# Differential attention on one core: weights turned after the second scores through three ring banks, and rotary partners fetched by DMA

## The chip, the cores and the metric

The kernel runs on one core of a Trainium2 chip. The metric is the device time of one execution in microseconds (us), lower is better. PE is TensorE, ACT is ScalarE, DVE is VectorE, POOL is GpSimd, SP is SyncE, whose only work here is to issue DMAs.

## What is computed

Two layers of a hybrid diffusion backbone over 1,024 latent and 128 context tokens of width 1,024. Each layer has a gated linear recurrence (branch A), differential attention (branch B), Fourier mixing (branch C), gated projections that merge the three, and an output projection. Float32 accuracy is needed, so a weight and an activation are each split into a high and a low part and multiplied three times. The change is in branch B:

```python
q_b = rms_norm(qb.reshape(B, T, H_B, 2, DH_B), qn_g)
k_b = rms_norm(kb.reshape(B, T, H_B, 2, DH_B), kn_g)
...
    q_b = axial_rope(q_b, rope)          # latent tokens only
    k_all = jnp.concatenate([axial_rope(k_b, rope), ctx[0]], axis=1)
...
    s = jnp.einsum('bqhmd,bkhmd->bhmqk', q_blk, k)
    p = jax.nn.softmax(s, axis=-1)
    w = p[:, :, 0] - lam * p[:, :, 1]
    return jnp.einsum('bhqk,bkhe->bqhe', w, v)
```

There are 4 heads (h = 0 to 3) of two maps (m = 0, 1). The rotary step needs, for each feature x1, its partner x2 sixteen features away: x1 cos - x2 sin and x1 sin + x2 cos.

## The kernel before

It is written by hand, engine by engine, with semaphores. The order on each engine is the order of the code.

**Weights.** SP loads 128x1024 blocks of the projection weights in the order of the list `ORDER` into two slots of `w_raw`. POOL splits each into `w_hi` and `w_lo` (two slots too) and counts up `w_split`. SP issues the load of block n when block n-2 is split, and POOL splits block n-2 when PE has finished all three tiles of block n-4. A tile (`tile`) is 24 matmuls that fill one bank of PSUM with 384 tokens of 128 output features. The tiles go round banks 0 to 2, and wait on `tile_free` of the bank until ACT has read what was there.

**Attention.** `attention(l, h)` walks nine positions (pos 0 to 8), each one block of 128 queries. Position 1 is the context block, which has 128 keys in place of 1,152. At each position PE computes first scores (`scores(pos, 0)`) in banks 3 to 5, then one tile of the next head's q, k, v or of this head's gate z as a filler (`FIRST_GAP`), then second scores (`scores(pos, 1)`) in the same banks. DVE takes the maximum (`greatest`), ACT the exponential (`exponentials`), and PE may write the next scores only when the exponential has been read (`b_exp`). DVE forms the weights from both (`weights`, semaphore `b_w`). PE transposes the weights of the position before (`transposed`, three groups of three) into a ring of banks 6 and 7, ACT copies them to `b_wt` (`weights_read`), and PE multiplies them with the values (`values`). Positions 0, 1 and 8 hold a second filler tile (`SECOND_GAP`).

**The next head's q and k** are prepared meanwhile. PE sums their squares (`head_sums`), ACT makes the reciprocal root (`head_rstd`), DVE scales (`normed`, at position 3 for q and 5 for k), PE multiplies with a permutation matrix (`rotated`, two matmuls of 512 columns) to bring each partner to its feature, and DVE adds the sine part (`turned`, at position 4 for q and 6 for k). `turned` stands on DVE between `greatest(pos, 0)` and `greatest(pos, 1)`. At the head's end ACT and DVE split q and k into high and low parts (`high_parts`, `low_parts`). The values are transposed by `values_turned` and copied by `read_values`. `output_sums` adds up the squares of the output of the head before.

Of the kernel before, what the change touches and what calls it, by code (L numbers as in the profile page):

```python
# [26 lines left out]
P = 128  # L27
# [7 lines left out]
HEADS = 4  # L35
# [12 lines left out]
IDENT, ONES, HEAD_ONES, ROT = range(4)  # L48
# [22 lines left out]
def weight_order():  # L71

    order = []
    a_block = lambda h, j: (("A", h, j), False, h * 5 + j)
    qkv = lambda h: [(("B", h, j), False, 20 + 3 * h + j) for j in range(3)]
    order += [a_block(0, j) for j in range(4)]
# [12 lines left out]
    return order  # L89
# [12 lines left out]
FIRST_GAP = (("q", 0), ("q", 2), ("k", 1), ("k", 2), ("v", 0), ("v", 1), ("v", 2), ("z", 0), ("z", 1))  # L102
SECOND_GAP = {0: ("q", 1), 1: ("k", 0), 8: ("z", 2)}
RING = 34


def mixer_kernel(nc, x_in, w_full, w_half, ada_first, ada_late, cond_rows, params, squares, masks, rope, dft_t, dft_c,
# [12 lines left out]
    off_m = off_c + 4 * 512 + (MASKS + 1) * P  # L120
# [14 lines left out]
    sq_c = at("sq_c", [P, 4, P], F32, off_c)  # L135
    mask = at("mask", [P, MASKS + 1, P], U8, off_c + 4 * 512)
# [17 lines left out]
    ident, ones, head_ones, rot_m = (sq_c[:, i, :] for i in range(4))  # L154
# [90 lines left out]
    with ctx:  # L245
        ps = ctx.enter_context(nc.psum_tensor("ps", [P, 8, 512], F32))

        def sem(name):
# [24 lines left out]
        b_raw_s, b_rs_s, b_qn_s, b_qk, b_vt_s, b_vtok, b_cache_k, b_cache_v, b_kv_out, b_hi, b_lo = (  # L273
            sem(n) for n in ("b_squares", "b_rstd", "b_normed", "b_qk",
                             "b_vt", "b_vtok", "b_cache_k", "b_cache_v", "b_kv_out", "b_hi", "b_lo"))
# [33 lines left out]
        seats = {}  # L309

# [35 lines left out]
        def _(pe):  # L346
            def take(*key):

                bank, nth = len(seats) % NT, len(seats) // NT
                seats[key] = bank, nth + 1  # L350
                if nth:
                    pe.wait_ge(tile_free[bank], nth)
                return bank

# [7 lines left out]
            def tile(l, name, t, kt=KD, hi=h_hi, lo=h_lo):  # L362
# [4 lines left out]
                bank = take(l, name, t)  # L367
# [60 lines left out]
            def recurrence(l, h):  # L428
                a = l * HEADS + h
                last = h + 1 == HEADS  # L430
                for i, (kind, lev, g) in enumerate(units):
# [49 lines left out]
                    if g == 2:  # L481
# [3 lines left out]
                        if last and point == "ub":  # L485
                            head_sums(l, 0, 1)
                            rotated(l, 0, 0)
                        for name, t in a_gap(h, point):
                            tile(l, name, t)
                        if last and point == "ub":  # L490
                            rotated(l, 0, 1)

            def head_sums(l, h, m):

                for t in range(NT):
                    pe.wait_ge(b_raw_s, (l * HEADS + h) * 6 + (3 * m + t + 1))
                    bank = take(l, "sum", h, m, t)
                    pe.matmul(ps[:, bank, 0:TILE], head_ones, (b_kt if m else b_qt)[:, cols_of(t)],  # L498
                              start=True, stop=True).then_inc(tile_done[bank], 1)

            def rotated(l, h, m):

                pe.wait_ge(b_qn_s, (l * HEADS + h) * 2 + (m + 1))
                for i in range(2):
                    bank = take(l, "rot", h, m, i)
                    pe.matmul(ps[:, bank, :], rot_m, (b_kn if m else b_qn)[:, i * 512:(i + 1) * 512],  # L506
                              start=True, stop=True).then_inc(tile_done[bank], 1)

            def values_turned(l, h):

                pe.wait_ge(b_vt_s, l * HEADS + h + 1)
                for g in range(3):
                    bank = take(l, "vt", h, g)
# [3 lines left out]
                    mm.then_inc(tile_done[bank], 1)  # L517

            def output_sums(l, h):

                for t in range(NT):
                    if t == 0:
                        pe.wait_ge(b_os_s, (l * HEADS + h) * CH + CH)
                    bank = take(l, "osum", h, t)
                    pe.matmul(ps[:, bank, 0:TILE], ones, b_os[:, cols_of(t)],
                              start=True, stop=True).then_inc(tile_done[bank], 1)

            def attention(l, h):
                a = l * HEADS + h
                ring = a * RING  # L530
# [15 lines left out]
                def transposed(pos, g):  # L546
                    nonlocal ring
                    i = BLOCKS[pos]
                    if g == 0:
                        pe.wait_ge(b_w, a * CH + (pos + 1))  # L550
                    if ring > 1:
                        pe.wait_ge(b_ev, ring - 1)
                    for c in range(1 if i == CTX else 3):
                        kt = 3 * g + c
                        mm = pe.transpose(ps[:, 6 + ring % 2, c * P:(c + 1) * P],  # L555
                                          b_e0[pos % 2][:, kt * P:(kt + 1) * P], ident)
                    mm.then_inc(b_tr, 1)
                    ring += 1

                def values(pos):  # L560
                    nonlocal ring
                    i = BLOCKS[pos]
                    if pos == 0:
                        pe.wait_ge(b_vtok, a * 3 + 3)
                        pe.wait_ge(b_cache_v, 16 * a + 16)
                    pe.wait_ge(b_ev, ring)
                    for kt in range(1 if i == CTX else CH):
                        mm = pe.matmul(ps[:, 6 + ring % 2, 0:P], b_v[:, CH if i == CTX else kt, :], b_wt[:, kt, :],  # L568
                                       start=(kt == 0), stop=(kt == CH - 1 or i == CTX))
                    mm.then_inc(b_tr, 1)  # L570
                    ring += 1

                for pos in range(CH):
                    before = 0 if pos == 0 else 1 if BLOCKS[pos - 1] == CTX else 3
                    scores(pos, 0)
                    if pos == 0 and h == 0:
                        values_turned(l, 0)
                    what, t = FIRST_GAP[pos]
                    tile(l, gap_block(h, what), t)
                    if pos == 0 and h:  # L580
                        output_sums(l, h - 1)
                    if before:
                        transposed(pos - 1, 0)
                    if before == 3:
                        transposed(pos - 1, 1)
                    scores(pos, 1)
                    if before == 3:
                        transposed(pos - 1, 2)
                    if pos in SECOND_GAP:
                        what, t = SECOND_GAP[pos]  # L590
                        tile(l, gap_block(h, what), t)
                    if h + 1 < HEADS:
                        if pos == 2:
                            head_sums(l, h + 1, 0)
                        if pos == 3:
                            rotated(l, h + 1, 0)
                        if pos == 4:
                            head_sums(l, h + 1, 1)
                        if pos == 5:
                            rotated(l, h + 1, 1)  # L600
                    if before:
                        values(pos - 1)
                for g in range(3):
                    transposed(CH - 1, g)
                values(CH - 1)
                if h + 1 < HEADS:
                    values_turned(l, h + 1)
                assert ring == (a + 1) * RING

            def fourier(l, g):  # L610
                g1 = l * HEADS + g
                if g == 0:
                    pe.wait_ge(c_tab, l * 32 + 32)
                    pe.wait_ge(b_ev, (l + 1) * HEADS * RING)
# [28 lines left out]
            for l in range(DEPTH):  # L643
# [9 lines left out]
                else:  # L653
                    for b in range(5):
                        pe.wait_ge(a_free[b], DEPTH * HEADS * uses[b])
                    pe.wait_ge(c_out, l * HEADS * 3)
                for h in range(HEADS):
                    attention(l, h)

                tile(l, ("C", 3), 0)  # L660
                output_sums(l, HEADS - 1)
                tile(l, ("C", 3), 1)
                tile(l, ("C", 3), 2)
# [55 lines left out]
        def _(act):  # L719
# [237 lines left out]
            def read_tile(l, h, what, t):  # L957
# [11 lines left out]
                elif what == "v":  # L969
                    ins = act.activation(b_vts[h >= 0][:, cols_of(t)], src, ACT.Copy)\  # L970
# [10 lines left out]

            def head_rstd(l, h, m):
                for t in range(NT):
                    act.wait_ge(*done(l, "sum", h, m, t))
                    act.activation((b_kt if m else b_qt)[:, cols_of(t)], seen(l, "sum", h, m, t), ACT.Ln,
                                   bias=epsc[:, 0:1], scale=1.0 / DH_B).then_inc(free(l, "sum", h, m, t), 1)
                    act.drain()
                    act.activation((b_kt if m else b_qt)[:, cols_of(t)], (b_kt if m else b_qt)[:, cols_of(t)],
                                   ACT.Exp, scale=-0.5).then_inc(b_rs_s, 1)
# [12 lines left out]
            def read_values(l, h):  # L1002

                for g in range(3):
                    act.wait_ge(*done(l, "vt", h, g))
                    src = seen(l, "vt", h, g).rearrange("p (c t) -> p c t", c=3)
# [6 lines left out]
                    act.sem_inc(free(l, "vt", h, g), 1)  # L1013
                    act.sem_inc(b_vtok, 1)

            def output_rstd(l, h):
                for t in range(NT):
                    act.wait_ge(*done(l, "osum", h, t))
                    act.activation(b_os[:, cols_of(t)], seen(l, "osum", h, t), ACT.Ln,
                                   bias=epsc[:, 0:1], scale=1.0 / P).then_inc(free(l, "osum", h, t), 1)  # L1020
# [13 lines left out]
            def attention(l, h):  # L1034
                a = l * HEADS + h
                ring = a * RING
# [14 lines left out]
                def weights_read(pos, g):  # L1051
                    nonlocal ring
                    k = 1 if BLOCKS[pos] == CTX else 3
                    act.wait_ge(b_tr, ring + 1)
                    act.activation(b_wt[:, 3 * g:3 * g + k, :],  # L1055
                                   ps[:, 6 + ring % 2, 0:k * P].rearrange("p (c t) -> p c t", c=k),
# [853 lines left out]
```

## Time and profile before

| | |
|---|---|
| median of 3 runs | 3161.82 us (3160.09 to 3166.55) |
| time of the profiled execution | 3163.95 us |
| its span, first to last instruction | 3161.9 us |
| PE busy | 3043.5 us, 96% |
| DVE busy | 1440.4 us, 46% |
| ACT busy | 1069.6 us, 34% |
| POOL busy | 698.7 us, 22% |
| attention, head 0 of layer 0 | about 494 to 607 us |
| head 1, head 2, head 3 | to 716, to 825, to 930 us |

Times inside the trace count from the start of the span. In a chain row, an x after a name counts the instructions. A projection tile shows there as `L358 x24`, weights times values as `L568`, transposes of weights as `L555`, scores as `L542` and `L543`, the permutation as `L506`.

### The profile page before, as it was taken

Reading aid. Unit: us, or ns where it says so; the run is one execution under the profiler, and the core shown is the slowest. Engines: PE = TensorE matmul, PEld = TensorE weight load, DVE = VectorE, ACT = ScalarE, POOL = GpSimd, SP = SyncE. Lnnn points to the kernel's source line nnn. Section 1 sums busy time; section 2 is a strip of 40 time slices with the busy share of each in tenths; the row PEclk is TensorE's granted clock in tenths of the full one; section 3 lists DMA queues with packets and bytes.
Section 4 is the critical chain, followed back from the end, with each engine's and each line's share of the span. In section 5 each row is a group of like instructions: output and inputs, shape, how many; then the busy total and the mean of one; then the engine's idle time right before and its main releaser. Section 6 shows DMA issues by size and latency. Waiting matters only on the chain.

```text
span 3161.9 us, 43735 instructions
## 1 busy us (share of the span) xinstructions
PE 3043.5 (96%) x18336; PEld 2941.6 (93%) x18336; DVE 1440.4 (46%) x1920; ACT 1069.6 (34%) x2036; POOL 698.7 (22%) x404
## 2 busy tenths in 40 slices
PE   7999999999999999999979999999999999999999
PEld 3999988898899999999969999888988999999999
DVE  4655674666542102266247655655655420112331
ACT  5244345656542101111043334456555430101010
POOL 1211111111111233333322111111111122333332
PEclk9999999999999999999999999999999999999999
DMA  5111111000011112154211011100000101212232
GB/s 208 39 31 38 38 49 33 24 23 30 31 71 32 34 42 76 44 160 160 85 44 34 31 38 39 45 31 32 24 30 29 71 28 41 71 47 77 74 111 73
DMA packets 54675, 175.23 MB, mean 55 GB/s; under 512 B 5968, under 2 KB 13136, under 8 KB 52688
## 3 DMA queue, kind: packets, MB, share of 16 engines
q1 hardware_dynamic: 28800, 92.29, 9.6%
q10 hardware_dynamic: 25680, 80.15, 6.9%
q8 instruction: 145, 2.38, 0.3%
q14 instruction: 50, 0.41, 0.0%
HBM read 151.45 MB, written 20.97 MB: 55 GB/s over the span
## 4 chain that ended last, share of the span: by engine, by line
PE 88%; DVE 4%; ACT 3%; ACTq 2%; issue 1%; DVEq 1%; DMA 0%
PE ps L358 66%; PE ps L460 4%; PE ps L568 4%; PE ps L542 2%; PE ps L543 2%; PE ps L555 2%; DVE stat L1603 1%; PE ps L626 1%; PE ps L506 1%; DVE b_qs L1583 1%; PE ps L498 1%; PE ps L628 1%; DVEq L1584 1%; ACT b_eb L1048 1%; PE ps L476 1%
## 5 line engine op out<-in xcount | busy, mean ns | idle before, releaser
L358 PE MATMUL ps<-h_hi,w_hi 128*128 128x384 f32 x3648 | 1242.8, 341 | 35.8 <-DVE h_lo L1396 14.7
L358 PE MATMUL ps<-h_hi,w_lo 128*128 128x384 f32 x3648 | 1226.5, 336 | 0.0
L358 PE MATMUL ps<-h_lo,w_hi 128*128 128x384 f32 x3648 | 1226.2, 336 | 0.0
L712 POOL CAST w_hi<-w_raw 128x1024 fp32r<-128x1024 f32 x200 | 203.4, 1017 | 2421.7 <-PE ps L358 2386.1
L358 PEld LDWEIGHTS ps<-h_hi,w_hi 128*128 128x128 f32 x3648 | 690.8, 189 | 42.6 <-issue 41.4
L358 PEld LDWEIGHTS ps<-h_hi,w_lo 128*128 128x128 f32 x3648 | 691.0, 189 | 1.0 <-issue 0.5
L358 PEld LDWEIGHTS ps<-h_lo,w_hi 128*128 128x128 f32 x3648 | 690.0, 189 | 0.0
L714 POOL TENSOR_TENSOR w_lo<-w_raw,w_hi 128x1024 fp32r<-128x1024 f32 x200 | 495.0, 2475 | 16.0
L1178 ACT ACTIVATE m_g<-ps 128x384 f32<-128x384 f32 x144 | 70.7, 492 | 757.3 <-PE ps L358 735.1
L1603 DVE TENSOR_REDUCE stat<-ps 128x1 f32<-128x1152 f32 (+1 forms) x144 | 177.9, 1235 | 240.7 <-PE ps L543 240.7
L1719 DVE TENSOR_TENSOR m_p<-ps,m_g 128x384 f32<-128x384 f32 x96 | 53.5, 558 | 373.9 <-PE ps L358 373.9
L358 PE MATMUL ps<-y_lo,w_hi 128*128 128x384 f32 x576 | 192.4, 334 | 0.0
L358 PE MATMUL ps<-y_hi,w_hi 128*128 128x384 f32 x576 | 192.4, 334 | 0.0
L358 PE MATMUL ps<-y_hi,w_lo 128*128 128x384 f32 x576 | 192.4, 334 | 0.0
L568 PEld LDWEIGHTS ps<-b_wt,b_v 128*128 128x128 f32 x1168 | 138.9, 192 | 33.5 <-ACT b_wt L1055 24.5
L568 PE MATMUL ps<-b_wt,b_v 128*128 128x128 f32 x1168 | 145.1, 277 | 17.4 <-ACT b_wt L1055 17.4
L542 PE MATMUL ps<-b_kh,b_qs 128*128 128x384 f32 (+1 forms) x400 | 146.6, 366 | 13.8 <-ACT b_eb L1048 9.0
L1719 DVE TENSOR_TENSOR X<-ps,m_g 128x384 f32<-128x384 f32 x48 | 26.8, 558 | 257.5 <-PE ps L358 257.5
L543 PE MATMUL ps<-b_kl,b_qs 128*128 128x384 f32 (+1 forms) x400 | 134.6, 337 | 0.0
L460 PE MATMUL ps<-a_q,a_km 128*128 128x128 f32 x1008 | 132.8, 286 | 0.0
L460 PEld LDWEIGHTS ps<-a_q,a_km 128*128 128x128 f32 x1008 | 127.6, 192 | 2.6 <-ACT a_km L859 1.1
L1048 ACT ACTIVATE b_ea<-ps,stat 128x1152 f32<-128x1152 f32 (+1 forms) x72 | 81.3, 1129 | 143.8 <-DVE stat L1603 143.7
(235 smaller groups left out, 3612.9 us busy)
## 6 DMA issues: line engine op xcount, KB each, us to landing
w_raw<-in_w_full SPq DMA_DIRECT2D x152, 512.0 KB, 3.5
ada_late<-in_ada_late ACTq DMA_DIRECT2D x32, 512.0 KB, 3.6
w_raw<-in_w_half SPq DMA_DIRECT2D x48, 256.0 KB, 2.6
ada_group<-in_ada_first ACTq DMA_DIRECT2D x8, 1024.0 KB, 16.2
X<-in_x_t ACTq DMA_DIRECT2D x8, 576.0 KB, 16.7
y_keep<-a_y ACTq DMA_DIRECT2D x8, 576.0 KB, 3.1
y_keep<-b_z ACTq DMA_DIRECT2D x8, 576.0 KB, 2.8
X<-y_keep ACTq DMA_DIRECT2D x2, 2304.0 KB, 12.0
```

The lines of the kernel that those rows point to most:

```text
L358: mm = pe.matmul(ps[:, bank, 0:TILE], w[:, slot, k, :], r[:, k, cols_of(t)], start=(k == 0 and i == 0), stop=(k == kt - 1 and i == 2))
L460: mm = pe.matmul(o, a_km[lev % 2][:, cs], both_ways(a_q2, c, 1 << lev), start=True, stop=True)
L542: pe.matmul(o, b_qs[:, m, i * P:(i + 1) * P], b_kh[:, m, ks], start=True, stop=False)
L543: mm = pe.matmul(o, b_qs[:, m, i * P:(i + 1) * P], b_kl[:, m, ks], start=False, stop=True)
L555: mm = pe.transpose(ps[:, 6 + ring % 2, c * P:(c + 1) * P], b_e0[pos % 2][:, kt * P:(kt + 1) * P], ident)
L568: mm = pe.matmul(ps[:, 6 + ring % 2, 0:P], b_v[:, CH if i == CTX else kt, :], b_wt[:, kt, :], start=(kt == 0), stop=(kt == CH - 1 or i == ...
L712: pool.tensor_copy(w_hi[:, slot, 0:kt, :], raw).then_inc(w_hi_done, 1)
L714: pool.tensor_tensor(w_lo[:, slot, 0:kt, :], raw, w_hi[:, slot, 0:kt, :].bitcast(F32), ALU.subtract).then_inc(w_split, 1)
L1048: act.activation(dst, src, ACT.Exp, bias=stat[:, pos % 3, m:m + 1], accum_out=stat[:, pos % 3, 2 + m:3 + m]).then_inc(b_exp, 1)
L1178: act.activation(m_g[:, t, :], seen(l, ("G", br, j), t), ACT.Sigmoid)\
L1603: dve.tensor_reduce(stat[:, pos % 3, m:m + 1], src, AX.X if ctx_block else AX.XY, ALU.max, negate=True).then_inc(b_max, 1)
L1719: dve.tensor_tensor(dst, seen(l, name, t), m_g[:, t, :], ALU.mult).then_inc(free(l, name, t), 1)
```

## The change

1. **Ring.** Weights, turned values and output sums use one ring of three banks, `RING = (2, 6, 7)`. In attention the filler tiles and head sums keep banks 0 and 1 only (`banks=2`).
2. **Order on PE.** All three groups of transposes stand after the second scores, followed at once by the values product, which waits for the copy of each group apart. `values_turned` of the next head moves behind that head's first scores.
3. **Fillers.** The gate z comes ahead of v, in the tiles and in `ORDER`. The second filler of position 1 moves to position 2. Head sums are spread over positions 1 to 4.
4. **Rotary partners.** The features of q and k are laid out so that a partner is 32 partitions away. The permutation matmuls are gone; SP copies four slices of 32 partitions from `b_qn` to `b_qt` (`b_kn` to `b_kt`) by DMA, and `turned` reads those. The copies are issued in the weight loop, after the load at a fixed place.

```diff
-FIRST_GAP = (("q", 0), ("q", 2), ("k", 1), ("k", 2), ("v", 0), ("v", 1), ("v", 2), ("z", 0), ("z", 1))
-SECOND_GAP = {0: ("q", 1), 1: ("k", 0), 8: ("z", 2)}
-RING = 34
+FIRST_GAP = (("q", 0), ("q", 2), ("k", 0), ("k", 2), ("z", 0), ("z", 1), ("z", 2), ("v", 0), ("v", 1))
+SECOND_GAP = {0: ("q", 1), 2: ("k", 1), 8: ("v", 2)}
+HEAD_SUMS = {1: ((0, 0), (0, 1)), 2: ((0, 2),), 3: ((1, 0), (1, 1)), 4: ((1, 2),)}
+RING = (2, 6, 7)
...
-        order += qkv(h + 1) if h + 1 < HEADS else [(("C", g), False, 52 + g) for g in range(3)]
-        order += [(("ZB", h), False, 32 + h)]
+        order += after(h + 1)[:2] + [(("ZB", h), False, 32 + h)] + after(h + 1)[2:]
...
+            def rotate(l, h, m):
+                src, dst = (b_kn, b_kt) if m else (b_qn, b_qt)
+                sp.wait_ge(b_qn_s, (l * HEADS + h) * 2 + (m + 1))
+                for r in range(0, P, 32):
+                    sp.dma_start(dst[r:r + 32, 0:T_LAT], src[r ^ 32:(r ^ 32) + 32, 0:T_LAT]).then_inc(b_rot[m], 16)
...
                         sp.dma_start(w_raw[:, n % 2, :], w_full[l, index]).then_inc(w_loaded[n % 2], 16)
+                    for h in range(HEADS):
+                        for m in range(2):
+                            if i == place[0, ("B", h, 1 + m)] + 3:
+                                rotate(l, h, m)
...
             def turned(l, h, m):
                 rs, dst = (b_kt, b_k) if m else (b_qt, b_q)
-                for i in range(2):
-                    cs = slice(i * 512, (i + 1) * 512)
-                    dve.wait_ge(*done(l, "rot", h, m, i))
-                    dve.tensor_tensor(rs[:, cs], ps[:, seat(l, "rot", h, m, i), :], b_rope[:, 1, cs],
-                                      ALU.mult).then_inc(free(l, "rot", h, m, i), 1)
+                dve.wait_ge(b_rot[m], (l * HEADS + h + 1) * 64)
+                dve.tensor_tensor(rs[:, 0:T_LAT], rs[:, 0:T_LAT], b_rope[:, 1, :], ALU.mult)
...
                 for pos in range(CH):
-                    before = 0 if pos == 0 else 1 if BLOCKS[pos - 1] == CTX else 3
                     scores(pos, 0)
-                    if pos == 0 and h == 0:
-                        values_turned(l, 0)
+                    if pos == 0:
+                        values_turned(l, h)
                     what, t = FIRST_GAP[pos]
-                    tile(l, gap_block(h, what), t)
+                    tile(l, gap_block(h, what), t, banks=2)
                     if pos == 0 and h:
                         output_sums(l, h - 1)
-                    if before:
-                        transposed(pos - 1, 0)
-                    if before == 3:
-                        transposed(pos - 1, 1)
                     scores(pos, 1)
-                    if before == 3:
-                        transposed(pos - 1, 2)
+                    if pos:
+                        transposed(pos - 1)
+                        values(pos - 1)
...
-                if h + 1 < HEADS:
-                    values_turned(l, h + 1)
```

The next piece is SP's queue before, from its start. All rows are loads of weight blocks.

```order
L698 DMA w_raw<-in_w_full 128x1024 [waits x_in7]
L698 DMA w_raw<-in_w_full 128x1024
L698 DMA w_raw<-in_w_full 128x1024 [waits w_split] x43
L696 DMA w_raw<-in_w_half 128x512 [waits w_split]
L698 DMA w_raw<-in_w_full 128x1024 [waits w_split]
```

The same queue now. The rows on `b_qt` and `b_kt` are the partner copies of head 0 and then of head 1.

```order
L699 DMA w_raw<-in_w_full 128x1024 [waits w_split] x23
L689 DMA b_qt<-b_qn 32x1024 [waits b_normed]
L689 DMA b_qt<-b_qn 32x1024 x3
L699 DMA w_raw<-in_w_full 128x1024 [waits w_split]
L689 DMA b_kt<-b_kn 32x1024 [waits b_normed]
L689 DMA b_kt<-b_kn 32x1024 x3
L699 DMA w_raw<-in_w_full 128x1024 [waits w_split] x2
L689 DMA b_qt<-b_qn 32x1024 [waits b_normed]
L689 DMA b_qt<-b_qn 32x1024 x3
L699 DMA w_raw<-in_w_full 128x1024 [waits w_split] x2
```

Each group of four copies is queued behind a weight load, which itself waits for a split. Head 1's k copies stand behind the load of block 29, the gate weights ZB of head 1.

DVE at position 6 of head 0, before: the first maximum, `turned` for k from PSUM, and the second maximum.

```order
L1603 TENSOR_REDUCE stat<-ps 128x1 [waits b_scores]
L1571 TENSOR_TENSOR b_kt<-ps,b_rope 128x512 [waits tile_done2]
L1571 TENSOR_TENSOR b_kt<-ps,b_rope 128x512 [waits tile_done0]
L1574 TENSOR_TENSOR b_k<-b_k,b_kt 128x1024
L1603 TENSOR_REDUCE stat<-ps 128x1 [waits b_scores]
```

The same place now.

```order
L1596 TENSOR_REDUCE stat<-ps 128x1 [waits b_scores]
L1565 TENSOR_TENSOR b_kt<-b_kt,b_rope 128x1024 [waits b_rotated_k]
L1567 TENSOR_TENSOR b_k<-b_k,b_kt 128x1024
L1596 TENSOR_REDUCE stat<-ps 128x1 [waits b_scores]
L1602 RECIPROCAL stat<-stat 128x2 [waits b_exp]
```

The place between the two maxima is kept, and what it waits for is a DMA in place of PE.

PE at position 3 of head 0, from the last matmul of the second scores to the next first scores, before.

```order
L543 MATMUL ps<-b_kl,b_qs 128x384
L555 MATMUL ps<-sq_c,b_ea_97 128x128 [waits b_ring_free]
L555 MATMUL ps<-sq_c,b_ea_97 128x128 x2
L506 MATMUL ps<-b_qn,sq_c 128x512 [waits tile_free1,b_normed]
L506 MATMUL ps<-b_qn,sq_c 128x512 [waits tile_free2]
L568 MATMUL ps<-b_wt,b_v 128x128 [waits b_ring_free]
L568 MATMUL ps<-b_wt,b_v 128x128 x8
L542 MATMUL ps<-b_kh,b_qs 128x384 [waits b_exp]
```

And now.

```order
L565 MATMUL ps<-sq_c,b_ea_97 128x128 [waits b_ring_free]
L565 MATMUL ps<-sq_c,b_ea_97 128x128 x2
L578 MATMUL ps<-b_wt,b_v 128x128 [waits b_ring_free]
L578 MATMUL ps<-b_wt,b_v 128x128 x2
L578 MATMUL ps<-b_wt,b_v 128x128 [waits b_ring_free]
L578 MATMUL ps<-b_wt,b_v 128x128 x2
L578 MATMUL ps<-b_wt,b_v 128x128 [waits b_ring_free]
L578 MATMUL ps<-b_wt,b_v 128x128 x2
L515 MATMUL ps<-b_kt,sq_c 128x384 [waits tile_free1,b_squares]
L515 MATMUL ps<-b_kt,sq_c 128x384 [waits tile_free0,b_squares]
L554 MATMUL ps<-b_kh,b_qs 128x384 [waits b_exp]
```

The permutation is gone, the values product waits three times for a third of its input, and two of k's head sums stand where the permutation was.

## Rows read from the trace of the kernel before

**Rows 1.** The page: busy time, and the chain that ended last by engine
```profile
PE 3043.5 (96%) x18336; PEld 2941.6 (93%) x18336; DVE 1440.4 (46%) x1920; ACT 1069.6 (34%) x2036; POOL 698.7 (22%) x404
...
PE 88%; DVE 4%; ACT 3%; ACTq 2%; issue 1%; DVEq 1%; DMA 0%
```

**Rows 2.** PE's waits: for whom, us in total, times, longest
```profile
PE ps L568 <- ACT b_wt L1055: 17.4, 30, 0.6
...
PE ps L555 <- ACT b_wt L1055: 11.6, 8, 2.2
```

**Rows 3.** The chain, positions 5 to 8 of head 0: start, us, what
```profile
557.85 4.16 PE ps L358 x24
...
564.05 1.72 PE ps L506 x4
...
568.82 4.16 PE ps L358 x24
...
575.05 0.50 ACT b_wt L1055
...
575.59 2.27 PE ps L568 x18
...
578.93 4.17 PE ps L358 x24
...
589.05 4.17 PE ps L358 x24
```

**Rows 4.** DVE in order of time, position 6 of head 0
```profile
569.03 1.35 DVE L1603 TENSOR_REDUCE stat<-ps 128x1 f32<-128x1152 f32 x1
570.30 1.28 DVE L1571 TENSOR_TENSOR b_kt<-ps,b_rope 128x512 f32<-128x512 f32 x2
571.67 1.23 DVE L1574 TENSOR_TENSOR b_k<-b_k,b_kt 128x1024 f32<-128x1024 f32 x1
574.72 1.36 DVE L1603 TENSOR_REDUCE stat<-ps 128x1 f32<-128x1152 f32 x1 [1.82 <-PE ps L543]
...
577.46 0.17 DVE L1609 RECIPROCAL stat<-stat 128x2 f32<-128x2 f32 x1 [1.38 <-ACT b_eb L1048]
...
578.66 1.42 DVE L1614 SCALAR_TENSOR_TENSOR b_ea<-b_eb,stat,b_ea 128x1152 f32<-128x1152 f32 x1
580.00 1.35 DVE L1603 TENSOR_REDUCE stat<-ps 128x1 f32<-128x1152 f32 x1
```

**Rows 5.** ACT in order of time, the exponential of position 6
```profile
576.11 1.22 ACT L1048 ACTIVATE b_eb<-ps,stat 128x1152 f32<-128x1152 f32 x1 [0.58 <-DVE stat L1603]
```

**Rows 6.** POOL in order of time, the split after position 6's tile
```profile
573.12 1.04 POOL L712 CAST w_hi<-w_raw 128x1024 fp32r<-128x1024 f32 x1 [28.94 <-PE ps L358]
574.24 2.36 POOL L714 TENSOR_TENSOR w_lo<-w_raw,w_hi 128x1024 fp32r<-128x1024 f32 x1
```

**Rows 7.** SP in order of time, the load that this split releases
```profile
576.62 0.33 SPq L698 DMA_DIRECT2D w_raw<-in_w_full  x1
```

**Rows 8.** DMA issues: count, KB each, median us to landing
```profile
w_raw<-in_w_full SPq DMA_DIRECT2D x152, 512.0 KB, 3.5
...
out_state_new<-a_fin ACTq DMA_DIRECT2D x8, 128.0 KB, 1.7
...
out_k_new<-b_kn ACTq DMA_DIRECT2D x8, 64.0 KB, 1.6
```

**Rows 9.** PE in order of time, with the idle time before: heads 0 and 3
```profile
500.49 0.66 PE L358 MATMUL ps<-h_hi,w_hi 128*128 128x384 f32 x1 [3.22 <-ACTq L1012]
...
860.29 0.44 PE L542 MATMUL ps<-b_kh,b_qs 128*128 128x384 f32 x1 [2.57 <-ACT b_eb L1048]
```

**Rows 10.** The chain: the tiles that follow those two waits
```profile
500.49 6.97 PE ps L358 x24
...
861.95 5.38 PE ps L358 x24
```

**Rows 11.** Stretches: us, busy of PE, PEld, DVE, ACT, POOL, granted clock, DMA, GB/s
```profile
500.40:506.20 5.80, 5.71 (x18) 5.74 (x19) 3.20 (x3) 1.04 (x3) 0.00 (x0) 0.51 0.00 0
```

**Rows 12.** DVE in order of time, low parts at the end of head 0
```profile
602.58 3.42 DVE L1583 TENSOR_TENSOR b_qs<-b_q,b_qs 64x1152 fp32r<-64x1152 f32 x1
...
608.43 1.35 DVE L1583 TENSOR_TENSOR b_qs<-b_q,b_qs 64x1152 fp32r<-64x1152 f32 x1
```

More of the change, by code:

```diff
@@ L45 @@
 KEYS = T
-IDENT, ONES, HEAD_ONES, ROT = range(4)
+IDENT, ONES, HEAD_ONES = range(3)
+SQUARES = 3
 MASKS = 5
@@ L75, in weight_order @@
     qkv = lambda h: [(("B", h, j), False, 20 + 3 * h + j) for j in range(3)]
+    after = lambda h: qkv(h) if h < HEADS else [(("C", g), False, 52 + g) for g in range(3)]
     order += [a_block(0, j) for j in range(4)]
@@ L152, in mixer_kernel @@
     SPACE = nc.sbuf_usable_end - off_s
-    ident, ones, head_ones, rot_m = (sq_c[:, i, :] for i in range(4))
+    ident, ones, head_ones = (sq_c[:, i, :] for i in range(SQUARES))
     off_b = off_s + EXT
@@ L346, in _, with take, ring_take @@
         def _(pe):
[L347 to L352, printed above, removed]
-                return bank
+            def take(*key, banks=NT):
+                bank = next(b for b in latest if b < banks)
+                latest.remove(bank)
+                latest.append(bank)
+                if uses_of[bank]:
+                    pe.wait_ge(tile_free[bank], uses_of[bank])
+                uses_of[bank] += 1
+                seats[key] = bank, uses_of[bank]
+                return bank
+            def ring_take(*key):
+                n = len(rings)
+                rings[key] = n
+                if n >= len(RING):
+                    pe.wait_ge(b_ev, n - len(RING) + 1)
+                return ring_of(*key)
             def product(slot, bank, t, k, kt, hi, lo):
@@ L360, in product, with tile @@
                 return mm
-            def tile(l, name, t, kt=KD, hi=h_hi, lo=h_lo):
+            def tile(l, name, t, kt=KD, hi=h_hi, lo=h_lo, banks=NT):
                 n = place[l, name]
@@ L366, in tile @@
                     pe.wait_ge(w_split, n + 2)
-                bank = take(l, name, t)
+                bank = take(l, name, t, banks=banks)
                 for k in range(kt):
@@ L486, in recurrence, with head_sum @@
                             head_sums(l, 0, 1)
-                            rotated(l, 0, 0)
                         for name, t in a_gap(h, point):
                             tile(l, name, t)
-                        if last and point == "ub":
-                            rotated(l, 0, 1)
+            def head_sum(l, h, m, t, banks=NT):
+                pe.wait_ge(b_raw_s, (l * HEADS + h) * 6 + (3 * m + t + 1))
+                bank = take(l, "sum", h, m, t, banks=banks)
+                pe.matmul(ps[:, bank, 0:TILE], head_ones, (b_kt if m else b_qt)[:, cols_of(t)],
+                          start=True, stop=True).then_inc(tile_done[bank], 1)
             def head_sums(l, h, m):
                 for t in range(NT):
[L496 to L503, printed above, removed]
-                for i in range(2):
-                    bank = take(l, "rot", h, m, i)
-                    pe.matmul(ps[:, bank, :], rot_m, (b_kn if m else b_qn)[:, i * 512:(i + 1) * 512],
-                              start=True, stop=True).then_inc(tile_done[bank], 1)
+                    head_sum(l, h, m, t)
             def values_turned(l, h):
@@ L512, in values_turned @@
                 for g in range(3):
-                    bank = take(l, "vt", h, g)
+                    bank = ring_take(l, "vt", h, g)
                     for c in range(3 * g, 3 * g + 3):
@@ L523, in output_sums @@
                         pe.wait_ge(b_os_s, (l * HEADS + h) * CH + CH)
-                    bank = take(l, "osum", h, t)
+                    bank = ring_take(l, "osum", h, t)
                     pe.matmul(ps[:, bank, 0:TILE], ones, b_os[:, cols_of(t)],
-                              start=True, stop=True).then_inc(tile_done[bank], 1)
+                              start=True, stop=True).then_inc(b_tr, 1)
             def attention(l, h):
                 a = l * HEADS + h
-                ring = a * RING
                 def scores(pos, m):
@@ L544, in scores, with transposed @@
                     mm.then_inc(b_sc, 1)
-                def transposed(pos, g):
-                    nonlocal ring
+                def transposed(pos):
                     i = BLOCKS[pos]
[L549 to L558, printed above, removed]
+                    pe.wait_ge(b_w, a * CH + (pos + 1))
+                    for g in range(1 if i == CTX else 3):
+                        bank = ring_take(l, "T", h, pos, g)
+                        for c in range(1 if i == CTX else 3):
+                            kt = 3 * g + c
+                            mm = pe.transpose(ps[:, bank, c * P:(c + 1) * P],
+                                              b_e0[pos % 2][:, kt * P:(kt + 1) * P], ident)
+                        mm.then_inc(b_tr, 1)
@@ L590, in attention @@
                         what, t = SECOND_GAP[pos]
-                        tile(l, gap_block(h, what), t)
+                        tile(l, gap_block(h, what), t, banks=2)
                     if h + 1 < HEADS:
[L593 to L604, printed above, removed]
+                        for m, t in HEAD_SUMS.get(pos, ()):
+                            head_sum(l, h + 1, m, t, banks=2)
+                transposed(CH - 1)
                 values(CH - 1)
-                if h + 1 < HEADS:
-                    values_turned(l, h + 1)
-                assert ring == (a + 1) * RING
             def fourier(l, g):
@@ L1035, in attention @@
                 a = l * HEADS + h
-                ring = a * RING
                 def exponentials(pos, m):
@@ L1087, in attention @@
                         act.wait_ge(y_out, 16 * (l * 8 + 4))
-                    for g in range(before):
-                        weights_read(pos - 1, g)
+                    if pos:
+                        weights_read(pos - 1)
                     exponentials(pos, 1)
-                    if pos in SECOND_GAP and pos < 8:
-                        read_tile(l, h, *SECOND_GAP[pos])
                     if h + 1 < HEADS:
```

148 lines of the change are left out of this document (73 added, 75 removed).

## Prediction, made before the changed kernel ran

> **What bounds the kernel now.** I read the page first. PE is busy 96% of the span and holds 88% of the chain that ended last [rows 1], so a microsecond off PE's work is a microsecond of time wherever nothing else takes over. Next, PE's waits, for what else is to be had: they are short, and the two largest in attention are for ACT's copies of turned weights, 17.4 us in 30 waits and 11.6 us in 8 [rows 2]. Then the chain through positions 5 to 8 of head 0, to see what a position costs. Counted from filler tile to filler tile, position 5 with its permutation takes 10.97 us (568.82 - 557.85), and positions 6 and 7 without one take 10.11 and 10.12 us [rows 3]. Last, DVE and ACT there, because each position also has a serial loop: maximum, exponential, weights, next maximum [rows 4, 5].
>
> **What the change takes away.**
> - Permutation matmuls: 1.72 us for a pair [rows 3], twice a head, 8 heads: 16 x 1.72 = 27.5 us.
> - The wait before the values product. At position 6 the copy of the last third runs 575.05 to 575.55 and the product starts at 575.59, after transposes that ended about 575.0 [rows 3]: 0.58 us. With all three groups together only the last third can still wait, and the first two are copied while PE turns the next. The new floor of a position is then PE's 9.3 us (tile 4.16, scores 2 x 1.05, transposes 1.0, values 2.0), or the loop: second scores' maximum 1.36, exponential about 1.3 with its read, weights 2.55 (577.46 to the maximum at 580.00), maximum 1.35, exponential 1.3, and 1.2 for the scores between [rows 4, 5], 9.1 us, plus some 0.25 because the exponential now stands behind the third copy, and semaphores. I take 9.65 against 10.12, 0.47 us saved at 22 positions (two in each of heads 0 to 2, five in head 3, two layers): 10.3 us.
> - The same wait in the last block of each head: 8 x 0.6 = 4.8 us.
> - Head 0's first tile waits 3.22 us for its bank, which the turned values held [rows 9], and then runs 6.97 us in place of 4.16 [rows 3, 10] at a granted clock of 0.51 [rows 11], the lower level of 1.2 GHz. In a ring of their own the values no longer block it: (3.2 + 2.8) x 2 layers = 12 us.
> - Head 3, position 2: 2.57 us of waiting for an exponential [rows 9], then a tile of 5.38 us [rows 10]. The tile that moves to position 2 covers that wait: (2.6 + 1.2 + 0.3 for slow scores) x 2 = 8.2 us.
>
> **What it costs in small.** With the permutations gone, positions 3 to 5 lose the cover of their copies: about 0.3 us each, 18 positions, 5.5 us. In heads 1 to 3 the output sums now stand in the ring behind the turned values, whose copies come only after the first exponential: 0.5 us x 6 = 3 us. The head's boundary I leave alone: first scores still wait for the low parts on DVE, where one operation takes 3.42 us beside a split and 1.35 us without [rows 12], and the split moves with the tiles. Gain so far: 27.5 + 10.3 + 4.8 + 12 + 8.2 - 5.5 - 3 = 54.3 us. Bounds: 40 (positions stay at 9.9, head 0 keeps half of its wait) and 66 (positions reach 9.3).
>
> **What it costs in large: k's partners are issued too late.** In the list of blocks, k's copies for the next head stand behind the load of the block six places after that head's q (the rows on SP show it). This load waits for the split of the block two before it, and that split waits for the last tile of the block two before that, which is this head's gate z. Its last tile is the filler of position 6. At that same position DVE must have the copies before it may take the second maximum. So a chain starts when the filler of position 6 ends. Counted from the start of that tile:
> - POOL begins the split at 4.30 (573.12 - 568.82) [rows 3, 6] and ends at 7.78. SP issues the load at 7.80 [rows 7], then four copies at 0.33 us each.
> - The copies land at 7.8 + x, and no row shows a copy within SBUF. Lower end: the last copy is issued 1.3 us after the load and takes 1.7 us as the 128 KB store does, x = 3.0. Upper end: 512 KB take 3.5 us against 1.6 us for 64 KB, so 1.9 us of that is data [rows 8]; the copies are another 512 KB behind the load, x = 5.4. They share a queue and its engines, so I take x = 5.0: 12.8.
> - DVE: two operations of 1.23 us, 15.4. Maximum 1.36, 16.8. Exponential 1.3, 18.2 [rows 4, 5]. Next first scores 1.05, and the next tile starts at 19.25 instead of 9.65.
>
> PE has only second scores, transposes and values to do in that time, so it stands idle for 9.6 us (7.6 to 10). After a 3.2 us idle the tile lost 2.8 us to the lower clock, after 2.6 us it lost 1.2 [rows 9, 10]; I add 2.5 us (1.2 to 2.8). The q copies stand behind an earlier load, are issued at position 3 and needed at 4, so they are hidden; so are head 0's, which come during the recurrence. The stall happens for heads 0, 1 and 2 of both layers: 6 x (9.6 + 2.5) = 72.6 us, bounds 6 x 8.8 = 53 and 6 x 12.8 = 77. Nothing else queues badly behind it: the load is wanted a whole head later, and ACT, which waits for the second maximum, has only work that PE needs afterwards.
>
> The Trainium skill, "DMA: Bandwidth & Descriptors", section "Queues, rings and completion order", says that each DMA engine takes the descriptors of a queue in ring order. By it the copies start only when the load's are taken and x is near 5, by the single store's row it would be 3.0: 57.6 us or 45.6 us of idle time over six heads. Its section "Anatomy of one DMA" fits, for the GpSimd queue, 2.0 us plus bytes over 436 GB/s; for load and copies together that is an estimate of 4.4 us, 54 us over six heads.
>
> **The sum.** 3163.95 (the profiled execution, span 3161.9 plus 2) - 54.3 + 72.6 = 3182.3 us. The median shown is 2.1 us under that execution, so I predict 3180.
>
> **Rivals.**
> - *Late k partners* (forecast), 3180, chance 0.70. For it: every link is a semaphore in the code and each duration a row.
> - *The partners are in time*, as when the load of that block is let go earlier than I read: 3162 - 54 = 3108, faster, chance 0.10. It decides if k's copies land less than some 3 us after the filler of position 6 ends; against it, the split alone takes 3.5 us [rows 6].
> - *The stall is there but is nearly paid back*: x = 3, no clock loss, positions at 9.3: 3162 - 66 + 46 = 3142, and mixtures up to 3160, faster or same. Chance 0.12. The store of 128 KB speaks for it; the slow tiles [rows 10] speak against it.
> - *Copies within SBUF are slow*, or two filler banks make tiles wait for ACT where three did not: at x = 10 the stall grows by 5 us, 30 us over six, 3210. Chance 0.08. For it, each copy touches 32 partitions only; against it, the queue's data rate in the rows.
>
> **Numbers.** A measurement of this kernel can tell some 0.2% (6.3 us) from no change. The range reaches from the paid-back case to the slow copies, 3142 to 3212. The forecast's own range is 3162 - 66 + 53 = 3149 to 3162 - 40 + 77 = 3199. Faster 0.20 (second rival, most of the third), same 0.10 (the rest of it and the forecast's low end), slower 0.70.
>
> **What would show it.** Right: no `L506`; in each of heads 0 to 2 one PE wait of 7 to 10 us before the first scores of position 7, released by the exponential, which waited for the maximum, which stood behind DVE's wait for a DMA; k's four copies some 8 to 9.5 us after the start of position 6's tile, just behind a `w_raw` load; a granted clock of 0.5 behind it; plain positions at 9.5 to 9.8 us; head 0's first tile 4.2 us long with no wait. Wrong: copies of k already landed when position 6 begins, plain positions still at 10.1, or DVE's wait for the DMA under 3 us.

## The result, and the profile after

| | before | changed |
|---|---|---|
| median | 3162.48 us (4 runs) | 3195.93 us (4 runs, 3193.82 to 3198.13) |
| ratio | | 1.0104, 95% interval 1.0092 to 1.0117 |
| span of the profiled execution | 3161.9 us | 3191.8 us |
| PE busy | 3043.5 us | 3022.4 us |

The changed kernel is 33.5 us slower, 1%, which is clear of the noise. The forecast was 3180 us, slower, with a range of 3142 to 3212. The page after, as in [rows 1]: busy time, and the chain by engine.

```profile
PE 3022.4 (95%) x18272; PEld 2936.7 (92%) x18272; DVE 1425.4 (45%) x1904; ACT 1066.5 (33%) x2036; POOL 688.2 (22%) x404
...
PE 87%; ACT 4%; DVE 3%; ACTq 2%; issue 1%; DMA 1%; POOL 1%; DVEq 1%; SPq 0%; POOLq 0%
```

PE is busy for 21 us less, yet the span is 30 us longer: PE lost work and gained idle time. POOL, SP and DMA have come into the chain, which none of them but a trace of DMA was in before. PE's waits after, as in [rows 2] (for whom, us in total, times, longest):

```profile
PE ps L554 <- ACT b_eb L1058: 68.9, 6, 11.9
PE ps L578 <- ACT b_wt L1065: 18.6, 22, 2.4
...
PE ps L538 <- ACTq L1025: 4.8, 6, 1.1
PE ps L528 <- ACT b_o L1073: 4.1, 6, 0.7
```

The first row is new: a wait of 11.5 us on average (11.0 to 11.9) that occurs six times, once in each head that prepares a next one. The chain of head 0 through position 6, where [rows 3 to 7] were taken (start, us, what):

```profile
558.09 4.18 PE ps L379 x24
...
562.40 1.05 POOL w_hi L717
...
563.52 2.37 POOL w_lo L719
...
565.90 0.33 SPq L699
...
566.28 0.51 SPq L689
...
566.83 0.59 SPq L689
...
567.47 0.59 SPq L689
...
568.10 4.95 DMA b_kt<-b_kn
...
573.07 1.22 DVE b_kt L1565
...
574.37 1.23 DVE b_k L1567
...
575.68 1.37 DVE stat L1596
...
577.08 0.36 ACT b_eb L1058
...
578.44 0.69 PE ps L554
```

Read it from the top: the gate tile ends, POOL splits the block after next, SP may issue a load and then the four copies, the last copy lands, DVE does the sine part and only then the maximum, ACT the exponential, and PE may write scores. Each piece is released by the one above it. PE's row there, and DVE's wait for the copies, with the idle time before each:

```profile
578.44 0.69 PE L554 MATMUL ps<-b_kh,b_qs 128*128 128x384 f32 x1 [11.89 <-ACT b_eb L1058]
```

```profile
573.07 1.22 DVE L1565 TENSOR_TENSOR b_kt<-b_kt,b_rope 128x1024 f32<-128x1024 f32 x1 [12.55 <-DMA b_kt<-b_kn]
```

The clock behind it, as in [rows 11] (us, busy of the five engines, granted clock, DMA share, GB/s):

```profile
578.40:585.00 6.60, 6.56 (x30) 6.56 (x31) 3.74 (x5) 1.63 (x4) 0.00 (x0) 0.77 0.01 2
585.00:590.00 5.00, 4.98 (x39) 4.74 (x38) 2.08 (x4) 3.30 (x8) 0.00 (x0) 1.00 0.00 0
```

PE, idle for 11.89 us before 578.44, works for part of the next 6.6 us at the lower level of 1.2 GHz, and is back at 2.4 GHz in the stretch after. The part is the six score matmuls above all: the granted clock is 0.50 from 578.40 to 580.70.

### The profile page after: what moved, and what is told of

It is laid out like the page before. It is cut to its first block, busy times and chain, and to the rows that moved or that the text cites. A ratio compares the mean times of both kernels' runs of the same rounds, so it can differ in the third digit from the quotient of the medians.

```text
span 3191.8 us, 43695 instructions
## 1 busy us (share of the span) xinstructions
PE 3022.4 (95%) x18272; PEld 2936.7 (92%) x18272; DVE 1425.4 (45%) x1904; ACT 1066.5 (33%) x2036; POOL 688.2 (22%) x404
## 4 chain that ended last, share of the span: by engine, by line
PE 87%; ACT 4%; DVE 3%; ACTq 2%; issue 1%; DMA 1%; POOL 1%; DVEq 1%; SPq 0%; POOLq 0%
PE ps L379 66%; PE ps L481 4%; PE ps L578 4%; PE ps L554 2%; PE ps L555 2%; PE ps L565 1%; PE ps L515 1%; PE ps L618 1%; DMA b_kt<-b_kn 1%; PE ps L620 1%; DVE stat L1596 1%; DVE b_kl L1574 1%; PE ps L497 1%; PE ps L629 1%; PE ps L479 1%
## 5 line engine op out<-in xcount | busy, mean ns | idle before, releaser
L1712 DVE TENSOR_TENSOR m_p<-ps,m_g 128x384 f32<-128x384 f32 x96 | 53.5, 557 | 375.2 <-PE ps L379 375.2
L554 PE MATMUL ps<-b_kh,b_qs 128*128 128x384 f32 (+1 forms) x400 | 148.6, 372 | 74.0 <-ACT b_eb L1058 68.9
L554 PEld LDWEIGHTS ps<-b_kh,b_qs 128*128 128x128 f32 x400 | 77.9, 195 | 79.7 <-ACT b_eb L1058 70.0
```

The source lines that it names most:

```text
L554: pe.matmul(o, b_qs[:, m, i * P:(i + 1) * P], b_kh[:, m, ks], start=True, stop=False)
L1712: dve.tensor_tensor(dst, seen(l, name, t), m_g[:, t, :], ALU.mult).then_inc(free(l, name, t), 1)
```

## The experiments

Twelve kernels ran. Eight (e1 to e4, p1, p2, q1, q2) ask where the time went, and four (b1, b2, c1, c2) ask whether more can be had. The kernel before ran beside each group, with medians of 3161.8 to 3164.6 us.

**e1, k's copies one load earlier.**

```diff
-                            if i == place[0, ("B", h, 1 + m)] + 3:
+                            if i == place[0, ("B", h, 1 + m)] + 3 - m:
```

> Only k's partner copies move, to behind the load one place earlier in the block list, which is let go after the last k tile of position 3 instead of the last z tile of position 6. Late-copies theory: the three PE waits of 11.6 to 11.9 us per layer vanish with their slow clock, 6 x (11.8 + 1.9) = 82 us, so 3196 - 82 = 3114 us, 48 us under the kernel before. Rival 1, the waits are owed to the shorter cover or the two filler banks: within 10 us of 3196. Rival 2, the wait only moves, since SP now stands at k's semaphore and weight loads come late: a PE wait for a split of several us shows, and the time stays over 3150.

Measured 3111.43 us, ratio to the kernel before 0.984 (0.9823 to 0.9856). None of the six long waits is left. SP issues head 1's k copies at position 5 (SP in order of time):

```profile
535.80 0.33 SPq L699 DMA_DIRECT2D w_raw<-in_w_full  x1
552.08 2.41 SPq L689 DMA_DIRECT2D b_kt<-b_kn  x4
566.65 28.43 SPq L699 DMA_DIRECT2D w_raw<-in_w_full  x2
```

The copies go at 552.08 where they went at 566.28. The next load goes at 566.65, when its split lets it, so SP's stand at k's semaphore held up no load. A move of one place in SP's queue is worth 84.5 us: 68.9 us of waits, and 15.6 us beyond them, 2.6 us a time. Most of these 15.6 us are slower work on PE. e1 runs the same 18272 matmuls in 3008.8 us of busy time, the changed kernel in 3022.4:

```profile
PE 3008.8 (97%) x18272; PEld 2923.2 (94%) x18272; DVE 1425.3 (46%) x1904; ACT 1066.5 (34%) x2036; POOL 690.1 (22%) x404
```

In layer 0, PE's busy time around each stall is 1.7 to 3.0 us longer than at the same place of e1, at a granted clock of 0.84 to 0.88 against 1.00. Behind head 1's the clock is lower once more at the start of head 2 (0.95 over 37 us, 1.4 us of PE's time). The first rival (shorter cover, two filler banks), at 3186 us or more, is out by 75 us.

**e2, DVE takes the sine part of k at position 7.** The copies stay late.

```diff
-                        if pos == 6:
+                        if pos == 7:
                             turned(l, h + 1, 1)
```

> The copies stay where they are; DVE takes the sine part of k one position later (7 in place of 6). Late-copies theory: in the changed kernel the copies land 15.0 us after position 6's tile began; DVE reaches the new place at about 12.3 and the second maximum of position 7 is wanted at about 15.2, so some 2 us of the wait are left per head: 3114 + 6 x 2 = 3126 us (3114 to 3135). Rival, another wait takes over: over 3160.

Measured 3131.67 us, 0.990 (0.9885 to 0.9915). DVE's wait for the copies falls from 78.3 to 21.8 us over its 8 places, the longest 3.3 us, and PE's waits there are 1.7 to 2.6 us in the heads of layer 0. The wait is thus a matter of when the copies land against where DVE's queue wants them. Moving either end cures it, this one not wholly.

**e3, v ahead of z again.** The edits: `order += after(h + 1) + [(("ZB", h), False, 32 + h)]`, `FIRST_GAP` with v at positions 4 to 6 and z at 7 and 8, and z's last tile at position 8.

> The changed kernel with its old filler order: v ahead of z, in the tiles and in the block list. The place 'three blocks behind k' is then a load that is released by the last k tile of position 3, as in e1, without touching SP's code. Late-copies theory: no wait at position 7, 3114 us +- 6. Rival, that it is the copies as such (DMA in place of PE) and not the order of z and v that costs: within 10 us of 3196.

Measured 3111.42 us, 0.9837 (0.9823 to 0.9852), not to be told from e1. The SP code is untouched, so copies by DMA are not late in themselves. The expectation names the place wrongly. The code counts k's copies from the next head's v block, three places behind it (`place[0, ("B", h, 1 + m)] + 3` with m = 1), not from k. With v ahead of z this is five places behind that head's q, and the load there is let go after the last k tile, at position 3. With z ahead, v and the copies with it move one place down, to a load that is let go after z's last tile, at position 6. e3 thus puts the copies where e1 puts them (552.58 in its trace, 552.08 in e1's). The loss came from two edits of the same change together: the copies' place was counted from v, and v was moved.

**e4, k's copies just ahead of the load.** `rotate(l, h, 1)` stands between SP's wait for the split and the load.

> k's four copies are issued just before the weight load at the same place, not just behind it. In the changed kernel they land 7.15 us after SP is let go: 0.37 for the load's issue, 1.8 for three copies' issues, 4.95 to land the last. The q copies, with no load ahead, land in 2.3 us. Theory that the 512 KB load ahead in the queue costs about 2.6 us: x = 4.2 us, 2.9 us less wait per head, 3196 - 17 = 3179 us. Rival, that k's copies are slow for another reason (all four together): only 0.4 us per head, 3193 us.

Measured 3179.9 us, 1.0056 (1.0041 to 1.0071). The same chain there:

```profile
563.74 2.37 POOL w_lo L721
566.12 0.51 SPq L689
566.67 0.59 SPq L689
567.30 0.59 SPq L689
567.94 2.33 DMA b_kt<-b_kn
570.29 1.23 DVE b_kt L1567
```

The last copy lands 2.33 us after its issue here, against 4.95 us with 512 KB of weights ahead of it. Over the six heads it is 2.33 to 2.35 us against 3.90 to 4.95. From SP's release to landing it is 4.2 us against 7.15 (6.2 to 7.15 over six). PE's six waits are 8.9 us each, against 11.0 to 11.9. The Trainium skill's "DMA: Bandwidth & Descriptors", section "Queues, rings and completion order", has each DMA engine take a queue's descriptors in order. The trace agrees, with 1.6 to 2.6 us for the load ahead. The run also gives a dose: 15.4 us less waiting over the six stalls (68.9 to 53.5) made 16.0 us less time. So the wait counts in full, and the loss beyond it was nearly the same for both lengths: 15.0 us over e1 here, 15.6 in the changed kernel.

**p1, the permutation on PE again.** e1 with `rotated` at positions 3 and 5, in the two filler banks.

> e1 with the partners by a permutation on PE again (positions 3 and 5), so that of the change only ring, order and fillers are left. If a permutation costs what its matmuls take (16 x 1.72 = 27.5 us) it gives 3111 + 27.5 = 3139 us, a little less where it covers a copy of weights (3133 to 3141); then ring, order and fillers alone are worth 22 to 29 us. Rival, that ring and order are worth nothing by themselves: 3162 us.

Measured 3178.96 us, 1.0056 (1.0041 to 1.0071), 68 us over e1 where 27.5 were expected. PE's waits show why, and the tile behind one of them in the chain (start, us, what):

```profile
PE ps L379 <- DVE b_qt L1577: 12.8, 6, 2.1
...
PE ps L379 <- DVE b_kt L1577: 12.3, 6, 2.0
```

```profile
544.71 5.97 PE ps L379 x24
```

The products fill both filler banks, and DVE reads them only a position later, behind that position's first maximum. The next tile waits 2.1 us for its bank, 25.1 us in 12 times. Behind q's products it then runs 5.97 us where 4.16 is its time at full clock, and behind k's 4.46. This run says nothing clean of the order alone. It shows that two filler banks and a permutation on PE don't go together.

**q1, spare matmuls.** e1 plus two 512-column products at positions 3 and 5 that hold no bank:

```diff
+            def spare(l):
+                bank = next(b for b in latest if b < 2)
+                pe.wait_ge(tile_free[bank], uses_of[bank])
+                for i in range(2):
+                    pe.matmul(ps[:, bank, :], head_ones, b_rope[:, 1, i * 512:(i + 1) * 512],
+                              start=True, stop=True)
...
+                        if pos in (3, 5):
+                            spare(l)
```

> e1 plus the permutation's matmuls as spare work: at positions 3 and 5 of heads 0 to 2 PE does two 512-column products of the rotary table, in a filler bank that is free and with a result that nobody reads. No bank is held and nothing waits. If PE's time in such a pair (1.72 us) comes out in full: 3111 + 12 x 1.72 = 3132 us (3129 to 3134), and what p1 lost beyond that (3179) is the wait for filler banks that DVE had still to read. If p1's loss was PE's work itself: over 3150. If PE has slack there: under 3120.

Measured 3133.35 us, 0.9905 (0.989 to 0.992). 21.9 us over e1 in 12 pairs is 1.83 us a pair: the 1.72 us of [rows 3] come out in full. PE is the bound there. For p1's 16 pairs this makes 29 us, its waits for banks are 25.1, and 12 tiles slowed as above make an estimated 13, together 67 of its 67.5 us: what p1 lost beyond the matmuls was the banks.

**p2, partners by DMA in the kernel before, nothing else.** The `rotate` code, b_rot waits, the feature layout and the one SBUF product in `turned`; `rotated` goes.

> The kernel before with partner copies by DMA and nothing else of the change. Its list has v ahead of z, so k's copies are let go at position 3 and are in time. 27.5 us of matmuls go, but at positions 3 and 5 they covered the copy of the last third of the weights (0.58 us and 0.27 us of start-up as at positions 6 and 7): 12 x 0.85 = 10 us come back. So 3162 - 27.5 + 10 = 3145 us (3140 to 3150). If the matmuls' time comes out in full: 3135 us. If the DMA is late here too: over 3170.

Measured 3143.98 us, 0.9942 (0.9927 to 0.9957): 18 us faster, with the expected 10 us given back. PE's waits for the copies of weights ahead of the values product rise in number from 30 to 42, and in total from the 17.4 us of [rows 2] to

```profile
PE ps L567 <- ACT b_wt L1063: 24.3, 42, 0.6
```

The 12 new ones are at positions 3 and 5, where the permutation had covered them. e1 is 33 us faster than this kernel. How these divide between the order on PE, the third bank and the moved fillers, no run shows.

**q2, a ring of two banks.** e1 with `RING = (6, 7)`.

> e1 with a ring of two banks (6 and 7) in place of three, all else the same. The third group of transposes then waits for ACT's copy of the first (ready about 1.05 us after the first group began, wanted at 0.66), and the values product for the copy of the second. Theory that the third bank is what lets all groups go at once: 0.4 to 0.5 us at each of 64 positions, 3111 + 29 = 3140 us (3130 to 3146). Rival, that the order on PE alone made the gain: within 8 us of 3111.

Measured 3185.28 us, 1.0064 (1.0047 to 1.0081), 74 us over e1 where 29 were expected. Its waits:

```profile
PE ps L528 <- ACTq L1025: 33.6, 8, 4.9
PE ps L565 <- ACT b_wt L1065: 27.1, 64, 1.8
```

The second row is the expected one: 64 waits, one at each full position, and a plain position takes 9.85 us where e1 takes 9.52. The first I had overlooked. At a head's start the third group of turned values waits for ACT's copy of the first, which stands behind an exponential, and a slow clock follows: the next tile takes 5.52 us in the chain, where 4.17 is usual.

**b1 and b2, two waits left in e1.** b1 puts `output_silu` behind the exponentials of position 1 and the output product behind its second maximum. b2 puts the wait for bank 2 ahead of the turned values instead of head 0's first scores.

> e1, with the gate's SiLU (two table loads, 3.7 us on ACT) behind the exponentials of position 1 in place of ahead of the copies of weights, and the output product on DVE behind that position's second maximum. In e1 the values product at position 1 waits 1.7 to 2.4 us for these copies in heads 1 to 3, 12.7 us in all. If nothing else is late: 3111 - 12 = 3099 us. If the next exponential or the copy at position 2 is late instead: 3105 to 3115.

> e1, with the wait for bank 2 (free of its last tile) ahead of the turned values in place of ahead of head 0's first scores. The first scores then wait for the roots of branch A alone, 0.5 us less in each layer. Expected 1 us faster, 3110 us, not to be told from e1; more (3105) only if PE then keeps its full clock there.

b1 measured 3108.13 us, 0.9828 (0.9814 to 0.9843), and b2 3113.13 us, 0.9845 (0.9828 to 0.9861): neither can be told from e1's 3111.43, and b1 missed the 3099 us it aimed at. In b1 the wait for weights falls from 18.5 us in e1 to the first row here, and part comes back as the second: tiles now wait for ACT to read a filler bank.

```profile
PE ps L578 <- ACT b_wt L1065: 7.6, 20, 0.5
PE ps L379 <- ACT b_qt L991: 5.3, 4, 1.3
```

**c2 and c1, the turned values copied ahead of the head's first exponential.** On e1 and on b1.

```diff
-                    exponentials(pos, 0)
                     if pos == 0:
                         read_values(l, h)
+                    exponentials(pos, 0)
```

> e1 with ACT's copies of the turned values ahead of the head's first exponential, for which ACT waits 2 to 3 us on DVE anyway. In e1 PE waits 0.7 us for the ring ahead of the output sums and then goes at the pace of these copies, six times. If that is the place where the ring order costs: 1 to 1.5 us a head, 3111 - 8 = 3103 us. If DVE's first maximum binds the head's start: 3111.

> The same edit on top of b1 (SiLU later). If the two act at different places, as their waits in e1 say, they add: 3108 - 8 = 3100 us. If both only move the wait to the same exponential of position 1: 3108.

c2 measured 3103.19 us, 0.9807 (0.9794 to 0.9821), 8 us under e1 as expected. The row `PE ps L538`, 4.8 us in the changed kernel, is no longer among the longest in c2. c1 measured 3103.41 us, 0.9807 (0.9794 to 0.9821): the two don't add. c2 is the fastest kernel of this study, 61 us under the kernel before as it ran beside it (3164.61 us) and 93 us under the changed one.

## Why the prediction was right, point by point

- **What bounds the kernel.** Right. A pair of permutation products, 1.72 us in the row, cost 1.83 us of time when put back as spare work (q1).
- **The gain, 54.3 us.** e1 and e3 are the change without the late copies, and gain 50.7 us and 50.7 us. By places, from e1's trace, first scores to first scores in layer 0: head 0 101.3 us against 112.6, head 1 105.4 against 108.9, head 2 105.6 against 108.9, head 3 to the tile behind it 100.9 against 105.5. The first scores of head 0 also stand 2.3 us earlier. If layer 1 is like layer 0, twice these five are 50 of the 50.7 us. That the sum is so near is partly luck, since terms missed both ways:
  - *Plain positions*: 9.65 us forecast, 9.52 measured, against 10.11 before, which is 13 us at 22 positions and not 10.3. The reason was partly wrong. I took the serial loop of DVE and ACT to set the 9.65, above a floor of 9.3 for PE. The loop doesn't bind: 9.52 is PE's own work without a gap (tile 4.17, scores 2 x 1.05, transposes 0.98, values 2.25). My floor had the values product at 2.0 us, where [rows 3] show 2.27. The chain of e1 through positions 6 to 8 holds only PE:

```profile
558.43 4.17 PE ps L379 x24
...
564.64 2.25 PE ps L578 x18
567.95 4.17 PE ps L379 x24
...
574.15 2.25 PE ps L578 x18
577.46 4.17 PE ps L379 x24
```

  - *Head 0's start*: its first tile no longer waits 3.22 us, and takes 4.59 us in e1's chain in place of the 6.97 of [rows 10]. But PE comes there earlier and waits 2.98 us for ACT's last read of v where it waited 2.09 before, so 4.7 us are gained in layer 0 and not 6.
  - *Head 3*: its terms add up to some 6.5 us a layer and it gave 4.6. Which of them fell short, its position 2 or another, no run shows.
  - *Small costs*: the output sums wait for the turned values' copies, 0.8 us a head in e1. In c2, without the wait, the second scores of heads 1 to 3 come 1.0 us sooner behind the first ones (8.8 us against 9.8). So this place cost some 6 us over six heads, not the 3 that I gave it. The rest of c2's 8 us is the wait for weights, 15.7 us in place of 18.5.
- **The late copies.** The chain was right in each link, and so was the count of six. This term was mis-sized: "bounds 6 x 8.8 = 53 and 6 x 12.8 = 77", value 72.6 us, measured 84.5 us (changed kernel less e1), above my upper bound. Of the step "The copies land at 7.8 + x ... so I take x = 5.0", x is 7.15 us in head 0 of layer 0 and 6.2 to 7.0 in the other five, outside the 3.0 to 5.4 that I bounded it by. A copy's issue takes 0.51 to 0.59 us on SP, not the 0.33 us of a weight load, so the last one starts 2.2 us after SP's release, not 1.3. It then lands after 4.95 us in that head: 2.33 for itself (1.7 in the row I used), 2.6 for the load ahead. The fit in the Trainium skill's "DMA: Bandwidth & Descriptors", section "Anatomy of one DMA", made an estimate of 4.4 us for both together and was further off. It is stated for another queue, and the issues are not in it. The rest of the chain, 4.30 to POOL and 7.80 to SP, was met to 0.01 us, and the last part from landing to scores took 5.4 us as forecast.
- **The clock.** 2.5 us a stall forecast, 2.6 measured as time beyond the waits, of which 2.3 us (13.6 over six) stand in PE's busy time.
- **The signs.** No permutation was left, the six waits hung on the chain that I had written down, and plain positions took 9.5 us. The wait was longer than the 7 to 10 us named, and head 0's first tile took 4.68 us, not 4.2.
- **Rivals.** "The partners are in time" was forecast at 3108 us if it held; e1 and e3 make it hold, and give 3111 us. "Copies within SBUF are slow" had x = 10. x is 6.2 to 7.15, and the copy alone is only 0.6 us slower than the row used: the four issues and the load ahead make up the rest.
- **The net.** +18.3 us forecast, +33.5 measured: 11.9 us more stall and 3.6 us less gain. Both misses went the same way. The time stayed in the range because that reached to 3212 for slow copies, and it is 3 us inside the upper end of the forecast's own range, 3199.

## What to carry to other kernels

When an engine's wait is satisfied by a DMA, follow the issuing queue back: what stands ahead of the issue there, and what that waits for, until you reach a piece of work that you can date. Here the answer lay in another edit of the same change. It swapped two blocks in the load order, and the copies, whose place was counted from one of them, went behind a load that is let go three positions later. Count a short chain of small DMAs by the issues of all of them and by what is ahead in the queue, not by the landing of one. And before you take a short operation off the bound engine, look at what it covered: the DMA copies alone gave 18 of 27.5 us (p2), and only with the new order is a pair of permutation products worth its full time (q1).

## What the runs showed of the hardware

- SP took 0.51 to 0.59 us to issue a 32x1024 float32 copy within SBUF (once 0.96) and 0.33 us for a 128x1024 load from HBM. The kind of transfer isn't all of it: in e4 a load issued just behind four copies took 0.58 us.
- The last of four such copies landed in 2.3 us with no load ahead of it, and in 3.9 to 4.95 us behind a 512 KB load in the same queue.
- Six PE stalls of 8.9 us (e4) and six of 11.0 to 11.9 us (changed kernel) lost nearly the same beyond themselves, 15.0 and 15.6 us. The granted clock was 0.50 for the 2.3 us behind the first of the longer ones.
